# Second products of a feed-forward network placed between the other tile's first products

### Which function is being tuned?

```
def swiglu(h, w1, w3, w2):
    return (jax.nn.silu(h @ w1) * (h @ w3)) @ w2

x = x + 0.5 * swiglu(rmsnorm(x, g_ffn1), w1a, w3a, w2a)
...
x = x + 0.5 * swiglu(rmsnorm(x, g_ffn2), w1b, w3b, w2b)
```

### What does the change do?

The list of items is put in another order; the items themselves stay. In a group, tile t0's four "ab" items stand first, and between them the two "y" items of tile t1 of the group before; then come t1's "ab" items, and between them the two "y" items of t0 of the same group. The last "y" items (and "ys") follow after the eighth group. With the sample tile "ys" of the group before stands after t0's "ab" items. GpSimd's loads are placed by a new function, which finds the last item that reads each block. The loops in the four engines' FFN functions change only so that `fg` comes out of the list.

```
 def ffn_plan(H):
+    t0, t1 = prompt_tiles(H)
     out = []
-    for p in range(2):
-        out += [("ab", fc, t) for fc in (2 * p, 2 * p + 1) for t in prompt_tiles(H)]
+    for fg in range(9):
+        back = [(fg - 1, "y", hf, t1) for hf in range(2)] if fg > 0 else []
+        if fg == 8:
+            out += back + ([(7, "ys", 0, 4)] if H == 1 else [])
+            break
+        ab = [(fg, "ab", fc, t0) for fc in range(4)]
+        out += ab[0:1] + back[0:1] + ab[1:3] + back[1:2] + ab[3:4]
+        if H == 1 and fg > 0:
+            out.append((fg - 1, "ys", 0, 4))
+        ab = [(fg, "ab", fc, t1) for fc in range(4)]
+        back = [(fg, "y", hf, t0) for hf in range(2)]
+        out += ab[0:1] + back[0:1] + ab[1:2]
         if H == 1:
-            out.append(("abs", p, 4))
-    out += [("y", hf, t) for t in prompt_tiles(H) for hf in range(2)]
-    if H == 1:
-        out.append(("ys", 0, 4))
+            out.append((fg, "abs", 0, 4))
+        out += ab[2:3] + back[1:2] + ab[3:4]
+        if H == 1:
+            out.append((fg, "abs", 1, 4))
+    return out
+def ffn_releases(l, f, H):
+    last = {}
+    for i, (fg, kind, j, t) in enumerate(ffn_plan(H)):
+        if kind in ("ab", "abs"):
+            hb = j // 2 if kind == "ab" else j
+            used = [("w1" + f, l, fg, hb, H), ("w3" + f, l, fg, hb, H)]
+        else:
+            used = [("w2" + f, l, fg, hb, H) for hb in range(2)]
+        for b in used:
+            last[b] = i
+    out = {}
+    for b, i in last.items():
+        out.setdefault(i, []).append(FBLOCK[b])
     return out
 ...
 def pe_ffn(K, M, pe, w, l, f, H):
     ...
-    for fg in range(8):
-        for kind, j, t in ffn_plan(H):
-            ...
+    for fg, kind, j, t in ffn_plan(H):
+        ...
 ...
 def pool_ffn(K, M, pool, w, l, f, H):
-    i = FBLOCK[("w1" + f, l, 0, 0, H)]
-    last = prompt_tiles(H)[-1]
-    for fg in range(8):
-        for kind, j, t in ffn_plan(H):
-            if kind == ("ab" if H == 0 else "abs") and t == (last if H == 0 else 4) and (j % 2 == 1 or H == 1):
-                hb = j // 2 if H == 0 else j
-                pool_f(K, M, pool, w, i + 6 + 2 * hb)
-                pool_f(K, M, pool, w, i + 7 + 2 * hb)
-            if (kind == "y" and H == 0 and t == last and j == 1) or kind == "ys":
-                pool_f(K, M, pool, w, i + 10)
-                pool_f(K, M, pool, w, i + 11)
-            yield kind
-        i += 6
+    ends = ffn_releases(l, f, H)
+    for i, (fg, kind, j, t) in enumerate(ffn_plan(H)):
+        for b in sorted(ends.get(i, [])):
+            pool_f(K, M, pool, w, b + 6)
+        yield kind
 
 
 def pool_norm(ts):
```

More of the change, by code:

```diff
@@ L537, in pe_ffn @@
     norm = ("ffn1" if f == "a" else "ffn2", l)
-    for fg in range(8):
-        for kind, j, t in ffn_plan(H):
[L540 to L547, removed]
+    for fg, kind, j, t in ffn_plan(H):
+        t0, n = TT[t]
+        if kind == "ab":
+            for wi in range(2):
+                blk = (("w1", "w3")[wi] + f, l, fg, j // 2, H)
+                v = fview(M, blk)
+                key = st + (fg, "ab"[wi], j, t)
+                ps = pe_bank(K, M, w, FB, key)
+                w.wait_ge(*f_loaded(K, blk))
+                for k in range(8):
+                    if fg == 0:
+                        w.wait_ge(*K.at("h", (norm, t, k)))
+                    ins = pe.matmul(ps[:], lhsT=v[:, k, (j % 2) * 128:(j % 2 + 1) * 128], rhs=M.hT[:, k, t0:t0 + n], start=(k == 0), stop=(k == 7))
+                ins.then_inc(*K.done(key))
+                K.block_end[blk] = key
+        elif kind == "abs":
+            for wi in range(2):
+                blk = (("w1", "w3")[wi] + f, l, fg, j, H)
+                v = fview(M, blk)
+                key = st + (fg, "ab"[wi], j, 4)
+                ps = pe_bank(K, M, w, FB, key)
+                for fc in range(2):
@@ L548, in pe_ffn @@
                     for k in range(8):
                         if fg == 0:
-                            w.wait_ge(*K.at("h", (norm, t, k)))
-                        ins = pe.matmul(ps[:], lhsT=v[:, k, (j % 2) * 128:(j % 2 + 1) * 128], rhs=M.hT[:, k, t0:t0 + n], start=(k == 0), stop=(k == 7))
-                    ins.then_inc(*K.done(key))
-                    K.block_end[blk] = key
-            elif kind == "abs":
-                for wi in range(2):
-                    blk = (("w1", "w3")[wi] + f, l, fg, j, H)
-                    v = fview(M, blk)
[L558 to L566, removed]
-                    K.block_end[blk] = key
[L568 to L593, removed]
@@ L594, in pe_ffn @@
-            yield kind
+                            w.wait_ge(*K.at("h", (norm, 4, k)))
+                        ins = pe.matmul(ps[:, fc * 64:(fc + 1) * 64], lhsT=v[:, k, fc * 128:(fc + 1) * 128], rhs=M.hT[:, k, t0:t0 + n],
+                                        start=(k == 0), stop=(k == 7))
+                ins.then_inc(*K.done(key))
+                K.block_end[blk] = key
+        elif kind == "y":
+            g0 = 512 * (t % 2)
+            for dc in range(4 * j, 4 * j + 4):
+                key = st + (fg, "y", dc, t)
+                ps = pe_bank(K, M, w, FB, key)
+                for fc in range(4):
+                    blk = ("w2" + f, l, fg, fc // 2, H)
+                    v = fview(M, blk)
+                    w.wait_ge(*f_loaded(K, blk))
+                    w.wait_ge(*K.at("g", st + (fg, fc, t)))
+                    ins = pe.matmul(ps[:], lhsT=v[:, fc % 2, dc * 128:(dc + 1) * 128], rhs=M.gT[:, fc, g0:g0 + 512], start=(fc == 0), stop=(fc == 3))
+                    K.block_end[blk] = key
+                ins.then_inc(*K.done(key))
+        else:
+            key = st + (fg, "y", 0, 4)
+            ps = pe_bank(K, M, w, FB, key)
+            w.wait_ge(*K.at("g", st + (fg, 0, 4)))
+            w.wait_ge(*K.at("g", st + (fg, 1, 4)))
+            for dc in range(8):
+                for fc in range(4):
+                    blk = ("w2" + f, l, fg, fc // 2, H)
+                    v = fview(M, blk)
+                    ins = pe.matmul(ps[:, dc * 64:(dc + 1) * 64], lhsT=v[:, fc % 2, dc * 128:(dc + 1) * 128], rhs=M.gT[:, fc, 1024:1088],
+                                    start=(fc == 0), stop=(fc == 3))
+                    K.block_end[blk] = key
+            ins.then_inc(*K.done(key))
@@ L1190, in act_ffn @@
     hist = []
-    for fg in range(8):
-        for kind, j, t in ffn_plan(H):
[L1193 to L1204, removed]
+    for fg, kind, j, t in ffn_plan(H):
+        if kind == "ab" or kind == "abs":
+            fc, n = (j, 512) if kind == "ab" else (j, 128)
+            key = st + (fg, "a", fc, t)
+            i = K.count.get("silu", 0)
+            tb.silu()
+            if len(hist) >= 2:
+                w.wait_ge(*K.at("g", hist[-2]))
+            w.wait_ge(*K.full(key))
+            act.activation(out=M.sg[i % 2][:, 0:n], in_=M.psum[K.bank_index(key)][:, 0:n], func=AF.Silu).then_inc(
+                *K.tick("act", "silu", st + (fg, fc, t), [key]))
+            hist.append(st + (fg, fc, t))
+        yield kind
     K.close("act", st + (H,))
@@ L1649, in dve_ffn @@
     st = ("ffn" + f, l)
[L1650 to L1674, removed]
@@ new lines, in dve_ffn @@
+    for fg, kind, j, t in ffn_plan(H):
+        t0, n = TT[t]
+        if kind == "ab":
+            key = st + (fg, "b", j, t)
+            i = K.count.get("g", 0)
+            g0 = 512 * (t % 2)
+            w.wait_ge(*K.at("silu", st + (fg, j, t)))
+            w.wait_ge(*K.full(key))
+            dve.tensor_tensor(out=M.gT[:, j, g0:g0 + 512], in0=M.sg[i % 2][:], in1=M.psum[K.bank_index(key)][:], op=ALU.mult).then_inc(
+                *K.tick("dve", "g", st + (fg, j, t), [key]))
+        elif kind == "abs":
+            key = st + (fg, "b", j, 4)
+            i = K.count.get("g", 0)
+            w.wait_ge(*K.at("silu", st + (fg, j, 4)))
+            w.wait_ge(*K.full(key))
+            dve.tensor_tensor(out=M.gT[:, 2 * j:2 * j + 2, 1024:1088], in0=M.sg[i % 2][:, 0:128].rearrange("p (f t) -> p f t", f=2),
+                              in1=M.psum[K.bank_index(key)][:, 0:128].rearrange("p (f t) -> p f t", f=2), op=ALU.mult).then_inc(
+                *K.tick("dve", "g", st + (fg, j, 4), [key]))
+        elif kind == "y":
+            for dc in range(4 * j, 4 * j + 4):
+                dve_add(K, M, dve, w, st + (fg, "y", dc, t), 0.5, dc, t, st + (fg, dc, t))
+        else:
+            dve_add(K, M, dve, w, st + (fg, "y", 0, 4), 0.5, 0, 4, st + (fg, "s", 4))
+        yield kind
```

### What does the profiler show before the change?

One profiled execution on the slowest core, in us unless ns is written; L12 is line 12 of the kernel. 1 busy time (PEld: TensorE's weight loads), 2 busy tenths in 40 slices (PEclk: granted clock), 3 DMA queues, 4 the chain that ended last, 5 costly groups with the idle time before them and its releaser, 6 DMA issues.

```text
span 4673.0 us, 69071 instructions; the slowest of 8 cores (4639.4 to 4673.0 us)
## 1 busy us (share of the span) xinstructions
PE 4281.1 (92%) x24808; PEld 2114.3 (45%) x24808; DVE 2135.6 (46%) x4077; ACT 1182.4 (25%) x2046; POOL 533.6 (11%) x698
## 2 busy tenths in 40 slices
PE   7999999998998788899999999999989968889998
PEld 3444444454344444444444444444444434444544
DVE  3534355555356244444344443474554544434444
ACT  2212122244131042321121122115332202433112
POOL 1110002100002101111111100120000120020110
PEclk8999999999999799899999999999999988989998
DMA  8676443534243455854655542534432443494553
GB/s 152 82 95 86 55 63 51 76 53 70 37 64 53 101 80 74 136 73 68 103 84 80 74 64 32 79 61 62 72 55 29 66 94 64 64 147 62 85 74 79
DMA packets 427436, 350.16 MB, mean 75 GB/s; under 512 B 11178, under 2 KB 364970, under 8 KB 427110
## 3 DMA queue, kind: packets, MB, share of 16 engines
q0 software_dynamic: 372608, 293.63, 45.1%
q1 hardware_dynamic: 54502, 52.12, 3.7%
HBM read 615.46 MB, written 23.85 MB: 137 GB/s over the span
## 4 chain that ended last, share of the span: by engine, by line
PE 80%; DVE 8%; DMA 5%; ACT 4%; issue 3%; SPq 0%; POOL 0%; DVEq 0%; ACTq 0%; POOLq 0%
PE ps L551 35%; PE ps L578 17%; PE ps L698 5%; PE ps L763 3%; PE ps L735 2%; PE ps L677 2%; PE ps L998 2%; PE ps L931 2%; DVE hT L1642 2%; PE ps L805 1%; PE ps L885 1%; DMA arena<-sret 1%; DVE arena L1777 1%; PE ps L564 1%; ACT L248 1%
## 5 line engine op out<-in xcount | busy, mean ns | idle before, releaser
L551 PE MATMUL ps<-hT,fring 128*128 128x512 bf16 x8192 | 1870.2, 386 | 22.0 <-DVE xT L1687 8.5
L551 PEld LDWEIGHTS ps<-hT,fring 128*128 128x128 bf16 x8192 | 807.3, 100 | 999.9 <-issue 101.6
L1659 DVE TENSOR_TENSOR gT<-sg,ps 128x512 bf16<-128x512 f32 x512 | 351.4, 687 | 1672.6 <-PE ps L551 1469.8
L1687 DVE SCALAR_TENSOR_TENSOR xT<-ps,xT 128x512 f32<-128x512 f32 x1254 | 846.7, 689 | 391.2 <-PE ps L578 280.6
L578 PE MATMUL ps<-gT,fring 128*128 128x512 bf16 x4096 | 946.7, 389 | 39.3 <-DVE xT L1687 26.1
L1201 ACT ACTIVATE sg<-ps 128x512 f32<-128x512 f32 (+1 forms) x576 | 322.2, 561 | 1741.4 <-PE ps L551 1638.4
L578 PEld LDWEIGHTS ps<-gT,fring 128*128 128x128 bf16 x4096 | 403.5, 100 | 535.3 <-issue 98.2
L698 PE MATMUL ps<-arena 128*128 128x512 bf16 x992 | 226.4, 385 | 27.0 <-DVE arena L1777 27.0
L248 ACT ACT_TABLE_LOAD x155 | 198.9, 1283 | 7.4 <-DVE hT L1642 4.7
L763 PE MATMUL ps<-mring,hT 128*128 128x512 bf16 (+1 forms) x816 | 190.1, 383 | 8.5 <-DMA mring<-w_in 8.5
L1642 DVE SCALAR_TENSOR_TENSOR hT<-xT,params_sb,arena 128x512 bf16<-128x512 f32 (+1 forms) x320 | 185.3, 651 | 15.2 <-ACT arena L1169 15.2
(11 more groups left out here) (198 smaller groups left out, 3225.2 us busy)
## 6 DMA issues: line engine op xcount, KB each, us to landing
fring<-w1a POOLq DMA_DIRECT2D x64, 512.0 KB, 7.5
fring<-w3a POOLq DMA_DIRECT2D x64, 512.0 KB, 9.0
fring<-w2a POOLq DMA_DIRECT2D x64, 512.0 KB, 7.3
fring<-w1b POOLq DMA_DIRECT2D x64, 512.0 KB, 6.3
fring<-w3b POOLq DMA_DIRECT2D x64, 512.0 KB, 8.9
fring<-w2b POOLq DMA_DIRECT2D x64, 512.0 KB, 7.3
mring<-w_in POOLq DMA_DIRECT2D x24, 1024.0 KB, 11.1
arena<-xp SPq DMA_DIRECT2D x16, 512.0 KB, 12.6
```

The lines of the kernel that those rows point to most:

```text
L551: ins = pe.matmul(ps[:], lhsT=v[:, k, (j % 2) * 128:(j % 2 + 1) * 128], rhs=M.hT[:, k, t0:t0 + n], start=(k == 0), stop=(k == 7))
L1659: dve.tensor_tensor(out=M.gT[:, j, g0:g0 + 512], in0=M.sg[i % 2][:], in1=M.psum[K.bank_index(key)][:], op=ALU.mult).then_inc(*K.tick("dve" ...
L1687: dve.scalar_tensor_tensor(out=x, in0=y, scalar=float(scale), in1=x, op0=ALU.mult, op1=ALU.add).then_inc(*K.tick("dve", "x", done, [key]))
```

### How fast was the old version?

| | |
|---|---|
| time, median of 3 | 4672.94 us |
| profiled execution, its time | 4674.54 us |
| profiled execution, its span | 4673.0 us (core 5; all cores 4639.4 to 4673.0) |
| mean granted TensorE clock | 0.956 (core 5) |
| TensorE matmul busy | 4281.1 us, 92% |
| VectorE / ScalarE / GpSimd busy | 2135.6 / 1182.4 / 533.6 us |
| chain that ended last | TensorE 80%, VectorE 8%, DMA 5%, ScalarE 4% |
| software DMA queue | 293.63 MB, 45.1% of 16 engines |

### What did the forecast say?

The prediction took TensorE, busy 92% of the span, to bound the kernel. Losses of 84, 35, 32 and 5 us (156) less 45 won gave 4673 + 111 = 4784 us; it predicted 4785 us, range 4690 to 4860.

### Did it help?

Run time went up by 3.5%.

The changed kernel takes 1.0352 times as long as the kernel before (95% interval 1.032 to 1.0383): 4838 us against 4674, 164 us more. Other executions of both kernels, up to 5394.93 us, were disturbed by a lower granted clock on one die; the ratio leaves them out. The profiled execution took 4832.46 us, its slowest core 4830.9 us.

What follows compares the result with a forecast made beforehand.

Steps and rivals of the forecast that it cites:

- Little is to be won, since the FFN products hardly wait.: TensorE, busy 92% of the span, waited only 22.0 + 39.3 us ahead of all first and second FFN products.
- A stall of about 5 us per group in the thin slots with the sample tile, and nearly 3 us more for the half clock behind it.: TensorE waits some 5 us for w2, landing about 9 us after release behind one 3.5 us first product; half clock adds nearly 3.
- The 3 us per stall: Half-clock cost behind a stall: after a 3.37 us wait, 16 matmuls took 6.37 us instead of 3.5.
- The term for these slots: Two thin slots with the sample tile, 7 groups each, 6 us each after a deduction for side items: 84 us lost.
- Two thin slots without the sample tile: Two first products (7 us) cover 9 us of landing; 16 groups at 2 us: 32 us lost.
- Two mixer slots with it: Mixer slots with the sample tile: 14 groups at 2.5 us, 35 us lost.
- the rest, 5 us: All loss outside the three named pairs of slots, put at 5 us.
- The credit of 45 us for steadier work of VectorE: VectorE's adds spread out, second products not waiting for a fresh activation: about 45 us won, part in the side stream.
- The prediction's rival: Side items hide most of w2's landing, VectorE steadier: loss about 20 us, gain 60, time 4633 us; no separate chance given.

### Why was the prediction right in the main, and where its terms were off?

First products are the matmuls with w1 and w3 ("ab"), second products those with w2 ("y"; "ys" for the sample tile), the release is the end of the last matmul that reads a buffer of the weight ring, and the side stream is the work of the other half that is woven between the items of an FFN. The eight FFNs are slots 0 to 7. Odd slots have the sample tile; 0, 3, 4 and 7 have little side work beside them (thin), the others a mixer.

**The main cause.** The change lets the last reader of a group's w2 blocks come so late that their successors land after TensorE needs them. In the half with the sample tile one first product of 3.5 us stands between the two readers, and both blocks are there only some 9 us after the release (8.9 us from the end of the sample tile's matmuls, at 2225.7 us, to the first matmul with the second block, at 2234.6, in one group of slot 3). After the change TensorE waited 56 times for w2, 111.8 us in all, where it had never waited for it, and ran at half clock behind many of these waits (44 us more busy time); the kernel takes 164 us more (1.0352 times, interval 1.032 to 1.0383). Three runs show that this is the cause. With the sample tile's second products moved ahead by one first product and nothing else, the changed kernel fell from 4838 to about 4720 us. With the same interleaving but four first products between the readers it took about 4654 us. The kernel before, in its old order, with only the w2 transfers held back, rose from 4674 to about 4810 us, 136 us of loss with no item moved.

**"Little is to be won, since the FFN products hardly wait."** Right. The kernel before stood idle for 22.0 and 39.3 us ahead of the first and the second products, and the interleaving without late transfers won 20 us in all.

**"A stall of about 5 us per group in the thin slots with the sample tile, and nearly 3 us more for the half clock behind it."** Right in mechanism and nearly in size. Slot 3 waited 30.8 us in 7 groups and slot 7 37.8, that is 4.4 and 5.4 us per group; TensorE's busy time there grew by 17.6 and 21.9 us, 2.5 and 3.1 per group. (The row gives 1.0 us from the release to the issue of the transfers where the prediction has 1.1; nothing hangs on it.) The 3 us per stall were read from a single wait, and hold as a mean only: the last section shows stalls with much less behind them. The granted clock fell to 0.95 and 0.94 from 0.99 and 1.00 in these slots. The matmuls behind a stall started 0.43 us apart against 0.22, which are the 1.2 and the 2.4 GHz level. The Trainium skill, "TensorE: Matmul & The Clock Gate", section "Wait — 56ns, not 53.3ns?", gives 426.7 ns at the lower and 215.7 ns at the upper clock for 512 columns; the trace agrees with both.

**The term for these slots was too small.** The prediction cut the stall of 5 + 3 us to 6 us per group for side items that might fall between, 84 us in all. It measured 112 us (50.2 and 61.8). The cut was not earned: slot 7, with 8.8 us per group, shows nothing hidden, and slot 3, with 7.2, little.

**The other loss terms were nearer.** Two thin slots without the sample tile: 32 us forecast, 29 measured. Two mixer slots with it: 35 us forecast, 23 measured. That 23 is a net figure, since the same slots gain 20.6 us in the run with four first products between the readers; by that measure the loss inside them is near 44 us, an estimate. Waits for w2 are 21.9 us of it, and what makes up the other half isn't shown. Two mixer slots without the sample tile were put into "the rest, 5 us" of loss and came out 10 us shorter, which is not more than one core differs from another there.

**The credit of 45 us for steadier work of VectorE was the step that failed most.** It stood for second products that no longer wait for a fresh activation and for VectorE's adds being spread out. With w2 on time (four first products between the readers) the kernel gained 20 us, and not by this mechanism: the idle time ahead of all first and second products fell by only 5.6 us (39.1 + 16.6 against 22.0 + 39.3). The waits for VectorE's multiplications ahead of the second products grew, from 3.2 to 12.1 us, and those for its adds only moved, from 26.1 us ahead of the second and 8.5 ahead of the first products to 32.4 ahead of the first. What the slowest core gained was busy time at a higher mean clock (4259.1 against 4281.1 us, 0.962 against 0.956), with as much idle time in all as before; which wait's going raised the clock wasn't isolated. So the 20 us don't bear out even a part of the credit: they came by another way.

**The sum.** 4785 us were forecast in a range of 4690 to 4860; 4838 us were measured. The 53 us between them are mostly these two terms, 28 us too little for the thin slots with the sample tile and 25 us too much credit. The prediction's rival, side items that hide the landing so that the time falls to 4633 us, had no ground in the thin slots; a time near it (4654 us) came only when the order itself gave w2 its slack.

### What carries over to other kernels?

When an order of items is changed in a kernel that streams weights through a ring, count for each buffer the work between its last reader and the first reader of what replaces it, and set it against the time from release to landing, both transfers of a pair together. Interleaving moves the last reader later even when every operation stays, and one small item at the wrong place (here 1.1 us of sample work) can hold a buffer that large work waits for. Price a stall of TensorE with the half-clock stretch behind it: here 72.5 us of new idle time in two slots came with 39.5 us more of busy time for the same matmuls.

### What did the runs show of the hardware that was not expected?

Two short stalls with two matmuls between them halved the clock: in slot 3 after the change waits of 2.22 and 2.20 us were followed by 14 matmuls that started 0.43 us apart. All 14 such pairs of slots 3 and 7 had a stretch at half clock behind them, but its length doesn't follow that of the waits. Behind 2.63 and 1.94 us, in the same slot, the 14 matmuls took only 4.70 us, so half of them ran at full clock again:

```profile
2074.48 0.59 PE L606 MATMUL ps<-gT,fring 128*128 128x512 bf16 x2 [2.63 <-DMA fring<-w2b]
2077.01 4.70 PE L606 MATMUL ps<-gT,fring 128*128 128x512 bf16 x14 [1.94 <-DMA fring<-w2b]
```

Some stalls had nothing behind them. In slot 3 of the kernel before with late w2 transfers:

```profile
2101.19 15.08 PE L578 MATMUL ps<-gT,fring 128*128 128x512 bf16 x62 [2.11 <-DMA fring<-w2b]
...
2148.43 0.59 PE L578 MATMUL ps<-gT,fring 128*128 128x512 bf16 x2 [1.73 <-DMA fring<-w2b]
2150.97 10.09 PE L578 MATMUL ps<-gT,fring 128*128 128x512 bf16 x46 [1.95 <-DMA fring<-w2b]
2164.43 3.61 PE L578 MATMUL ps<-gT,fring 128*128 128x512 bf16 x16 [3.37 <-DVE xT L1687]
```

Waits of 1.79 and 2.11 us cost the 62 matmuls behind them some 1.5 us (64 take 13.98 at full clock). Waits of 1.73 and 1.95 us, one group later, cost nothing: 46 matmuls in 10.09 us are 0.22 us each. Nor did the wait of 3.37 us, with 16 matmuls in 3.61 us behind it, where a wait of the same length in the kernel before had 16 in 6.37. So one stall read from a trace doesn't give the price of the next; the mean over the 14 groups of slots 3 and 7 was 2.8 us of busy time per group (39.5 / 14).

With the sample tile's second products one first product earlier the waits for w2 in slots 3 and 7 fell to 7.3 and 6.6 us in all and the clock stayed at 1.00 there. So the time isn't proportional to the waiting: 78 us less waiting for w2 came with 118 us less in all.
